# Four weight units as products of 64 rows in the two row halves of TensorE, in two phases with a wait between

### Which function is being tuned?

```python
def memory_attention(h, mem_h, wq, wk, wv, wo):
    q = (h @ wq).reshape(b, s, MEM_HEADS, MEM_HEAD_DIM)
    k = (mem_h @ wk).reshape(b, -1, MEM_HEADS, MEM_HEAD_DIM)
    v = (mem_h @ wv).reshape(b, -1, MEM_HEADS, MEM_HEAD_DIM)
    ...
```

### What was edited?

The value units are computed by a new function in place of `by_rows`. It makes of each 128-row product two 64-row products, one of rows 0 to 63 and one of rows 64 to 127, and issues them next to each other for different token tiles, so for different banks. In the first phase of a unit the lower half takes token tile 0 and the upper half tile 1; in the second phase it is the other way round. Between the phases TensorE waits until its last matmul of the first has completed; before units 1 to 3 it waits in the same way for the unit before. One semaphore is new, and one is saved by counting `trig_ready` twice.

```diff
-        (ang_ready, trig_ready) = map(sem, ("ang_ready", "trig_ready"))
+        trig_ready = sem("trig_ready")
...
+        halves_done = sem("halves_done")
...
-                    act.wait_ge(ang_ready, 1)
+                    act.wait_ge(trig_ready, 1)
...
-                                        ALU.min, ALU.max).then_inc(ang_ready, 1)
+                                        ALU.min, ALU.max).then_inc(trig_ready, 1)
...
-            dve.wait_ge(trig_ready, 1)
+            dve.wait_ge(trig_ready, 2)
...
+            def by_row_halves(name, i):
+
+                rows_there(name, i)
+                k = U0[name] + i
+                for phase in range(2):
+                    if phase:
+                        pe.wait_ge(halves_done, i + 1)
+                    elif i:
+                        pe.wait_ge(unit_used, k)
+                    for r in range(2):
+                        for p, (x_, w_) in enumerate(((xT_hi, w_hi), (xT_hi, w_lo), (xT_lo, w_hi))):
+                            for h in range(2):
+                                for half in range(2):
+                                    t = (phase + half) % 2
+                                    rows_ = slice(64 * half, 64 * half + 64)
+                                    at = 1024 * r + 512 * h
+                                    last = pe.matmul(dn[:, t, 512 * h:512 * h + 512], x_[rows_, 2 * i + r, t * P:t * P + P],
+                                                     w_[HOME[k]][rows_, at:at + 512],
+                                                     start=i == 0 and phase == 0 and r == 0 and p == 0,
+                                                     stop=i == 3 and phase == 1 and r == 1 and p == 2,
+                                                     skip_group_check=True)
+                    last.then_inc(unit_used if phase else halves_done, 1)
...
             for i in range(4):
-                by_rows("mv", i)
+                by_row_halves("mv", i)
```

### What does the profiler show before the change?

One profiled execution on the slowest core, in us unless ns is written; L12 is line 12 of the kernel. 1 busy time (PEld: TensorE's weight loads), 2 busy tenths in 40 slices (PEclk: granted clock), 3 DMA queues, 4 the chain that ended last, 5 costly groups with the idle time before them and its releaser, 6 DMA issues.

```text
span 955.6 us, 14286 instructions
## 1 busy us (share of the span) xinstructions
PE 944.0 (99%) x5183; PEld 802.6 (84%) x5183; DVE 662.1 (69%) x838; ACT 611.0 (64%) x1051; POOL 80.5 (8%) x105
## 2 busy tenths in 40 slices
PE   9999999999999999999999999999999999999997
PEld 7888888787888888888889789889999898888886
DVE  5655556676666565657679798795666668787887
ACT  6677776566666768686657586555455375665654
POOL 4300000010010000000100914000000010000000
PEclk9999999999999999999999999999999999999999
DMA  9965656543247556565546253334653537465541
GB/s 313 292 201 178 214 176 219 177 147 140 95 162 249 179 197 198 181 206 184 184 133 199 78 176 108 118 132 137 222 188 115 176 91 234 160 219 176 199 152 45
DMA packets 110180, 166.04 MB, mean 174 GB/s; under 512 B 5748, under 2 KB 84884, under 8 KB 110004
## 3 DMA queue, kind: packets, MB, share of 16 engines
q1 hardware_dynamic: 108104, 160.45, 50.3%
q0 software_dynamic: 1872, 4.93, 1.7%
q10 hardware_dynamic: 160, 0.07, 0.0%
HBM read 164.38 MB, written 1.05 MB: 173 GB/s over the span
## 4 chain that ended last, share of the span: by engine, by line
PE 92%; DVE 3%; ACT 3%; issue 1%; DMA 0%; POOLq 0%; ACTq 0%; POOL 0%; DVEq 0%
PE ps L2194 25%; PE ps L2196 24%; PE ps L2195 24%; PE ps L2484 6%; PE ps L2490 3%; PE ps L2237 1%; PE ps L2954 1%; DVE spare_lo L1410 1%; PE ps L2627 1%; PE ps L2218 1%; PE ps L2610 1%; PE ps L2890 0%; ACT arena L852 0%; DMA rows_f<-in_ffn_pre 0%; PE ps L2287 0%
## 5 line engine op out<-in xcount | busy, mean ns | idle before, releaser
L1410 DVE TENSOR_TENSOR w_lo<-raw,w_hi 128x2048 fp32r<-128x2048 f32 (+2 forms) x142 | 321.5, 2274 | 81.4 <-ACT w_hi L647 81.3
L647 ACT ACTIVATE w_hi<-raw 128x2048 fp32r<-128x2048 f32 (+2 forms) x142 | 267.0, 1889 | 40.8 <-PE ps L2196 31.1
L2194 PE MATMUL ps<-w_hi,xT_pair 128*128 128x512 f32 (+2 forms) x722 | 275.1, 381 | 0.8 <-DVE w_lo L1422 0.6
L2196 PE MATMUL ps<-w_hi,xT_pair 128*128 128x512 f32 (+2 forms) x722 | 270.8, 375 | 0.0
L2195 PE MATMUL ps<-w_lo,xT_pair 128*128 128x512 f32 (+2 forms) x722 | 270.4, 374 | 0.0
L2194 PEld LDWEIGHTS ps<-w_hi,xT_pair 128*128 128x128 f32 x722 | 135.8, 188 | 26.3 <-issue 1.8
L2196 PEld LDWEIGHTS ps<-w_hi,xT_pair 128*128 128x128 f32 x722 | 135.8, 188 | 24.4
L2195 PEld LDWEIGHTS ps<-w_lo,xT_pair 128*128 128x128 f32 x722 | 136.0, 188 | 22.6
L852 ACT ACTIVATE arena<-arena 32x128 f32<-32x128 f32 x288 | 88.3, 307 | 3.3 <-DVE arena L1521 0.2
L2195 PE MATMUL ps<-w_lo,hT_hi 128*128 128x512 f32 x224 | 87.2, 389 | 0.0
L2196 PE MATMUL ps<-w_hi,hT_lo 128*128 128x512 f32 x224 | 87.2, 389 | 0.0
(11 more groups left out here) (364 smaller groups left out, 1295.3 us busy)
## 6 DMA issues: line engine op xcount, KB each, us to landing
raw<-in_ffn_w_gu SPq DMA_DIRECT2D x84, 512.0 KB, 4.6
raw<-in_ffn_w_down SPq DMA_DIRECT2D x44, 512.0 KB, 3.9
raw<-in_w_ffn_up SPq DMA_DIRECT2D x44, 512.0 KB, 4.8
raw<-in_w_in SPq DMA_DIRECT2D x34, 512.0 KB, 4.6
raw<-in_w_out SPq DMA_DIRECT2D x24, 512.0 KB, 4.4
raw<-in_w_ffn_down SPq DMA_DIRECT2D x22, 512.0 KB, 4.3
raw<-in_w_mem_k SPq DMA_DIRECT2D x8, 512.0 KB, 4.0
raw<-in_w_mem_v SPq DMA_DIRECT2D x8, 512.0 KB, 4.4
```

What stands on the lines that cost most here:

```text
L647: act.activation(w_hi[HOME[k]][:, 0:n], raw[k % RING][:, 0:n], ACT.Copy).then_inc(rounded, 1)
L1410: TTn(w_lo[HOME[k]][:, 0:n], raw[k % RING][:, 0:n], w_hi[HOME[k]][:, 0:n].bitcast(F32), ALU.subtract).then_inc(resid, 1)
L2194: pe.matmul(out_, lh, rh, start=first, stop=False, **kw)
L2196: return pe.matmul(out_, ll, rh, start=False, stop=last, **kw)
```

### What were the times without the change?

| | |
|---|---|
| time, median of 3 runs | 957.39 us (957.13 to 957.41) |
| span of the profiled execution | 955.6 us |
| TensorE busy (matmul / weight load) | 944.0 us (99%) / 802.6 us (84%) |
| VectorE / ScalarE / GpSimd busy | 662.1 / 611.0 / 80.5 us |
| the four value units, with their transposes | 679.20 to 703.34 us |

### Faster or slower?

The edit hardly moved the run time (+0.3%).

The changed kernel takes 960.07 us (median of 8 runs, 959.8 to 960.31) where the kernel before took 957.27 beside it: 2.80 us more, a ratio of 1.003 (95% interval 1.0021 to 1.0039). The span of its profile is 958.5 us against 955.6. `L2352` is the new matmul.

The account below looks back on a forecast made before the run. The prediction took TensorE's own stream, not any wait, to bound the value units. Products 0, middle waits 1.2 and switches 1.2 us gave +2.4 us on 957.39, so 959.8 us, range 957.8 to 961.8.

Parts of the forecast that it names:

- the likeliest case: Four value units: a pair takes 0.2275 us like the full product, waits and switches add 2.4 us; chance 0.45.
- The bound: Whole kernel: TensorE busy 944.0 of 955.6 us, so time added on it inside a stage counts nearly in full.
- The products: Value units: a pair of 64-row products takes the full fp32r product's 0.2275 us; cost 0.
- The rival that the fixed part of 0.0125 us would go: Value units: pairs step at 0.215 us, 1.2 us saved, 958.6 us in all; chance 0.28.
- The prediction's other estimate from a page: Value units: from the skill's section on packing small matmuls, a pair at 0.217 us, total near 958.8 us.
- Side by side or not: Value units: rival that each half product stands alone, 21.8 us more, 981.6 us in all; chance 0.08.
- Weight loads: Value units: loads double to 48 of 64 rows a unit, covered by the stream; cost 0.
- The middle wait: Between a unit's phases, four times: TensorE waits for its last matmul, 0.21 plus 0.095 us, 1.2 us together.
- The ways in and out: Switches into and out of row halves, four times: 0.205 + 3 x 0.12 + 4 x 0.155 = 1.2 us.
- the part without a row: Loss in the transposes behind the last pairs of a unit: between 0 and 0.11 us, taken as 0.05.
- The wait for the unit before: Before units 1 to 3: hidden by the four transposes, cost 0; without them 0.21 us each.
- Neighbours and semaphore: Transposes and weight slot releases up to about 0.6 us a unit later, with slack; shared semaphore adds no instruction; cost 0.

Follow-up runs that it names:

- own_banks: Changed kernel with each row half adding into banks of its own and both waits removed, output not the reference's: 958.46 us.
- quarters: own_banks with products of 32 rows in four row quarters, each quarter with a bank of its own: 958.87 us.
- one_half_at_a_time: own_banks with all twelve products of the lower half, then all twelve of the upper, in each phase: 970.91 us.

### Why was the prediction right?

It forecast 959.8 us, 2.4 over, for the likeliest case; measured are 960.07 and 2.80. The mechanisms of that case are the ones that the runs show. Two of its sizes were low, and nothing made up for them. Point by point:

*The bound.* Time added on TensorE inside the stage counted in full: 2.81 us in the stretch and 0.09 ahead of it are the 2.9 of the spans, against 2.80 in the medians.

*The products, taken as 0.* Right. A pair takes 0.23 us at the start of a unit and 0.2275 once it has run for a while (own_banks), as the full product did. The rival that the fixed part of 0.0125 us would go (0.28) falls, though both it and the value taken lay within rows of that trace. What told them apart was comparing rows 4 with rows 5, the same number form with and without the split, and not with the form in question. The page of the Trainium skill whose warm figure is N ÷ 2.4 GHz plus about 2.5 ns ("TensorE: Matmul & The Clock Gate", the section on the wait at 56 ns) would have the step at 0.216 us; no run here shows that for fp32r, whole or in halves or quarters. The prediction's other estimate from a page, 0.217 us a pair, fails in the same way: what it took from the page is how much a second tile adds to the span of one pack, which is not the step of a stream. Where the 0.0125 us comes from stays open.

*Side by side or not (0.08).* They run side by side, also where two results a column time leave the array: pairs and fours start together, and one half alone needs 0.23 us a product.

*Weight loads, taken as 0.* Right, with room: with twice as many again a unit lasts 6.29 us for 6.28 (quarters).

*The middle wait, taken as 0.305 each and 1.22 in all.* The mechanism is right and the size low: own_banks against the change gives 0.38 each, 1.5 in all. The gap was forecast at 0.44 us and is 0.45, the late step behind it at 0.095 and is 0.10 to 0.11. The remaining 0.05 is mostly the pace of the second phase, which starts anew. That term's 0.3 us is the larger part of the miss, which is 0.5 in the span (2.9 for 2.4) and 0.4 in the time.

*The ways in and out, taken as 1.2 us.* own_banks against the kernel before leaves 24.89 - 23.61 = 1.28 us in the stretch (its own is 679.70 to 704.59) and the 0.09 ahead of it: 1.37, so the term was 0.17 low. It was not the part without a row that failed. Behind the last group of transposes no pair comes, and there the PE timeline of own_banks shows that part alone:

```profile
704.18 0.66 PE L2219 MATMUL ps<-cst,xs 128*128 128x128 f32 x4
704.59 0.36 PE L2195 MATMUL ps<-xT_pair,w_hi 128*128 128x256 f32 x1
```

It is 0.41 us, where before it was 0.35, so 0.06 over for 0.05 taken; with the 0.09 ahead of the transposes a way out costs 0.15, as forecast. What was low is the way in behind transposes. From the first transpose to the next pair 0.59 us pass for 0.36 before, 0.23 over. If 0.06 of it belongs to the transposes there too, 0.17 is left for the way in, and the late step behind it adds 0.12 - 0.085, about 0.03: 0.20 for 0.12 taken, three times.

*The wait for the unit before, taken as 0.* Right: 0.59 us from transposes to pair with and without it.

*Neighbours and semaphore, 0.* No wait for `w_lo` or the transposed tiles appears in the stretch, and the stages before and behind are as long as they were.

The test of the forecast profile: the middle gap was to be 0.44 us and is 0.45, and 0.1 us more was to stand ahead of the transposes, where 0.09 is measured. The units together were to last 26.5 us, and 26.42 looks like a hit, but that is luck. The 26.5 is 24.14 + 2.4, and the 24.14 begin 0.52 us before the first value product. Counted from that product, as the 26.42 are, the forecast is 23.61 + 2.4 = 26.0, and the miss is 0.4 us here too.

### What carries over to other kernels?

Splitting the rows of a full product into row groups gives TensorE no time: a group of two or four takes the step of the one product that it replaces. It can pay where the products have few rows anyway, since a 64-row product alone takes 0.23 us and two in different halves take no longer; and then the two halves need not alternate strictly. Each change between whole rows and row groups and back costs about 0.4 us (0.35 on top of what the transposes cost before, where they stand between), and each wait of TensorE for its own last matmul about 0.35; both are to be counted before the form is chosen, and a wait of this kind can be put behind work of another kind, as the transposes here.

### What did the runs show of the hardware that was not expected?

A row group can start products while earlier ones in the program, of the other group, still wait for theirs: by three to four steps at each border in one_half_at_a_time (0.8 us saved at each). The Trainium skill says that matmuls start and end in program order ("TensorE: Matmul & The Clock Gate", the section on packing small matmuls); these rows speak against it for the starts, when the groups differ. So a kernel in which two matmuls in different row groups add into one bank should not take their order from the program; what comes out if it does, no run here shows.
